# PEER block kernel: 40 rows of keys computed densely in place of 32, with the gating, the selections and the second products rearranged

**Profiler page.** The page is one execution under the profiler, slowest core; times in us unless marked ns, Lnnn a source line. Parts: engine busy times, 40 slices in busy tenths (PEclk is TensorE's granted clock), DMA queues, the critical chain, the costliest instruction groups (busy, mean ns, idle before and its releaser), DMA issues.

```text
span 1717.5 us, 18722 instructions
## 1 busy us (share of the span) xinstructions
PE 1334.3 (78%) x6900; PEld 937.9 (55%) x6900; DVE 1195.2 (70%) x2071; ACT 191.7 (11%) x401; POOL 878.8 (51%) x603
## 2 busy tenths in 40 slices
PE   6878997999999999974347676667776667777766
PEld 4437786887888888861013343434443434445532
DVE  7869898876599999997768788864453444434442
ACT  2013664002111111120000000000000000000000
POOL 3401232332244544546678888875555556455652
PEclk8999998999999999996767676788998889889988
DMA  9998887899798889969899999999999999999997
GB/s 380 421 420 312 319 328 296 363 422 364 301 367 344 305 347 386 351 261 393 327 378 372 367 402 386 393 377 407 389 416 403 408 385 408 404 379 405 404 368 307
DMA packets 108084, 633.90 MB, mean 369 GB/s; under 512 B 29130, under 2 KB 29386, under 8 KB 32458
## 3 DMA queue, kind: packets, MB, share of 16 engines
q0 software_dynamic: 73728, 397.69, 58.5%
q1 hardware_dynamic: 34272, 235.09, 34.3%
HBM read 769.84 MB, written 2.10 MB: 449 GB/s over the span
## 4 chain that ended last, share of the span: by engine, by line
DMA 29%; PE 25%; DVE 17%; POOL 15%; issue 13%; ACT 1%; POOLq 0%; DVEq 0%; SPq 0%; ACTq 0%
DMA ada_ring<-in_peer_u,lru_sq 21%; PE ps L830 13%; PE ps L626 9%; DVE ada_ring L1257 6%; DMA ada_ring<-in_w_ada 5%; POOL ada_ring L567 5%; DVE ada_ring L1623 3%; POOL w_ring L589 3%; POOL hT L589 2%; POOL mixedT L589 2%; POOL keys_sb L589 2%; DMA ada_ring<-in_peer_v,sqsum 1%; POOL mixer L589 1%; DMA w_ring<-in_w_chunks 1%; PE ps L798 0%
## 5 line engine op out<-in xcount | busy, mean ns | idle before, releaser
L567 POOL DMA_INDIRECT ada_ring<-in_peer_u,lru_sq x230 | 385.0, 1674 | 362.6 <-DVE picks L1623 286.0
L1623 DVE CUSTOM_DVE_ANT_0 ada_ring<-ada_ring,first 128x2048 f32<-128x2048 f32 x128 | 290.1, 2290 | 308.1 <-DMA ada_ring<-in_peer_u,lru_sq 308.1
L927 PE MATMUL ps<-keys_sb,mixer 128*32 128x512 f32 x248 | 158.7, 801 | 158.7 <-DMA w_ring<-in_peer_v,sqsum 158.7
L1623 DVE CUSTOM_DVE_ANT_0 ada_ring<-ada_ring,silu_row 128x2048 f32<-128x2048 f32 x102 | 230.2, 2288 | 62.7 <-DMA ada_ring<-in_peer_u,lru_sq 62.7
L927 PE MATMUL ps<-hT,mixer 128*32 128x512 f32 x496 | 158.8, 799 | 145.3 <-DMA mixedT<-in_peer_v,sqsum 145.3
L1257 DVE CUSTOM_DVE_ANT_0 ada_ring<-ada_ring,silu_row 128x2048 f32<-128x2048 f32 x96 | 226.4, 2369 | 31.6 <-DMA ada_ring<-in_w_ada 30.6
L895 PE MATMUL ps<-mixer,w_ring 128*128 128x256 f32 x1024 | 229.4, 382 | 5.8 <-DVE x2T L1663 5.8
L895 PEld LDWEIGHTS ps<-mixer,w_ring 128*128 128x128 f32 x1024 | 192.0, 190 | 50.4 <-issue 18.0
L626 PE MATMUL ps<-hT,w_ring 128*128 128x256 f32 x960 | 214.8, 384 | 3.2 <-DMA w_ring<-in_w_chunks 2.4
L626 PEld LDWEIGHTS ps<-hT,w_ring 128*128 128x128 f32 x960 | 183.1, 193 | 30.2 <-DMA w_ring<-in_w_chunks 2.8
L927 PEld LDWEIGHTS ps<-hT,mixer 128*32 128x32 f32 x496 | 39.6, 141 | 244.6 <-issue 244.6
(11 more groups left out here) (262 smaller groups left out, 1697.8 us busy)
## 6 DMA issues: line engine op xcount, KB each, us to landing
ada_ring<-in_w_ada SPq DMA_DIRECT2D x96, 1024.0 KB, 9.0
w_ring<-in_dense SPq DMA_DIRECT2D x55, 1024.0 KB, 8.9
w_ring<-in_w_chunks SPq DMA_DIRECT2D x48, 1024.0 KB, 9.4
w_ring<-in_w_qkv SPq DMA_DIRECT2D x16, 640.0 KB, 11.1
mixer<-in_dense SPq DMA_DIRECT2D x9, 1024.0 KB, 9.1
ada_ring<-in_peer_u,lru_sq POOLq DMA_INDIRECT x230, 12.7
x2T<-in_xT SPq DMA_DIRECT2D x1, 2048.0 KB, 8.1
first<-in_gates SPq DMA_DIRECT2D x1, 1024.0 KB, 14.2
```

What stands on the lines that cost most here:

```text
L567: g.indirect_dma_start(u_rows[u_slot(n)], None, peer_u, bass.IndirectOffsetOnAxis(ap=u_idx[:, n:n + 1], axis=0), bounds_check=NKEY * NKEY ...
L927: last = mm(bank[ACC_BANKS[q]][g_ * GROUP:(g_ + 1) * GROUP, :], value_w[w % 2][:, at_:at_ + GROUP], v_rows[quad_set(k) * 4 + g_][:, q * 51 ...
L1623: v.tensor_tensor_reduce(u_rows[slot], u_rows[slot], h_token[t], 1.0, 0.0, ALU.mult, ALU.add, dots[t][:, m:m + 1]).then_inc(s_u_used, 1)
```

**Old kernel.**

- median of 3 runs: 1725.51 us (1721.47 to 1733.69)
- the profiled execution: time / span: 1719.41 us / 1717.5 us
- PE busy: 1334.3 us (78%)
- DVE busy: 1195.2 us (70%)
- GpSimd (POOL) busy: 878.8 us (51%)
- HBM read: 769.84 MB, 449 GB/s over the span
- dense slots loaded: 64, 1024 KB each

**Task.**

```python
def peer_ffn(t, w_q, sub_keys, u_tab, v_tab):          # t: 256 tokens x 2048
    q = (tf @ w_q).reshape(T, PEER_HEADS, 2, PEER_HALF)         # 8 heads
    s = jnp.einsum('thpd,hpnd->thpn', q, sub_keys)              # 128 keys per half
    sv, si = lax.top_k(s, PEER_TOPK)                            # 16
    cand_s = sv[:, :, 0, :, None] + sv[:, :, 1, None, :]
    cand_i = si[:, :, 0, :, None] * PEER_N_KEYS + si[:, :, 1, None, :]
    top_s, pos = lax.top_k(cand_s..., PEER_TOPK)
    idx = jnp.take_along_axis(cand_i, pos, axis=-1)             # of 128 * 128 experts
    g = jax.nn.softmax(top_s, axis=-1)
    ...
        act = jax.nn.gelu(jnp.einsum('cd,chkd->chk', xc, u_tab[ic]))
        w = gc * act
        return jnp.einsum('chk,chkd->cd', w, v_tab[ic])
```

**Change tried.** Forty rows of keys are computed densely. The arena gets a second part of 8 rows in the second slot of w_ring; the v tables of the second products come in halves of 512 KB that alternate in the first slot; gates and joins go by 8 tokens, with a join for each part of the arena; the selections from w = 8 on, with what follows them, come after later dot products; the quads start after 96 gathers of u. The host packs the dense tables by the same DENSE. Left out below are the ranges of small buffers, the points in the order at which indices and weights are turned over on PE, and the renumbered waits on s_join in expert_map and gain_rows.

```diff
@@ -43,16 +43,17 @@
 HEADS = PH * TT
 GROUP = 32
 SPLIT = 8
-DENSE = 32
+DENSE = 40
+MIXER_ROWS = 32
 FIRST_PICKED = float(DENSE * NKEY)
 ROWS_END = float(NKEY * NKEY)
 ROUND = 12582912.0
-GTOK = 16
+GTOK = 8
 GB = TOK // GTOK
 GATHERS = HEADS * TOPK
 QUADS = GATHERS // 4
-EARLY = 5 * TOPK
-TAIL_QUAD = 58
+EARLY = 6 * TOPK
+TAIL_QUAD = 54
 
 
 COLS = {}
...
@@ -136,7 +137,13 @@
 
     if n < 3:
         return 5 + n
-    return (n - 3) % 5 if n < DENSE else 1 + n % 2
+    return (n - 3) % 5 if n < 33 else (0, 1, 3, 4)[(n - 33) % 4]
+
+
+def downs_of(k):
+
+    a, b = (max(0, min(2 * DENSE, (m - DOWN_QUAD) * 5 // 2)) for m in (k, k + 1))
+    return range(a, b)
 
 
 def turn(slot_of, n):
...
@@ -167,17 +174,17 @@
 UNITS = 6
 FIRST_UNIT_CHUNK = 2
 EARLY_EXP = (5, 8, 11, 14)
-SELECT_DOTS = {7 * w - 5: w for w in range(1, HEADS)}
-UP_EXP = {1: 4, 5: 5, 9: 6, 13: 7, 18: 8, 22: 9, 27: 10, 31: 11}
-UP_GELU = {3: 0, 11: 1, 20: 2, 28: 3}
-HOT_DOTS = tuple(106 + 3 * b for b in range(GB))
-LAST_JOIN_DOT = 155
+SELECT_DOTS = {(7 * w - 5 if w < PH else 54 + 11 * (w - PH) if w < 12 else 97 + 7 * (w - 12)): w for w in range(1, HEADS)}
+UP_EXP = {1: 4, 5: 5, 9: 6, 13: 7, 18: 8, 24: 9, 30: 10}
+UP_GELU = {3: 0, 9: 1, 17: 2, 26: 3}
+HOT_DOTS = tuple(122 + 3 * b for b in range(GB // 2))
+LAST_JOIN_DOT = 171
 DOWN_DOTS = tuple(quad_after(DOWN_QUAD + 8 * j + 7) + 4 for j in range(3))
-INDEX_OUT = {54 + 12 * w: w for w in range(HEADS)}
-INDEX_IN = {66 + 12 * w: w for w in range(HEADS)}
-NORM_DOTS = {max(8 * w - 2, w + 1): w for w in range(HEADS)}
-WEIGHTS_OUT = {max(18 + 16 * w, 68 + 12 * w): w for w in range(HEADS - 1)}
-WEIGHTS_IN = {max(21 + 16 * w, 78 + 12 * w): w for w in range(HEADS - 1)}
+INDEX_OUT = {(54, 68)[w] if w < 2 else 70 + 12 * w: w for w in range(HEADS)}
+INDEX_IN = {(66, 82)[w] if w < 2 else min(82 + 12 * w, 255): w for w in range(HEADS)}
+NORM_DOTS = {(max(8 * w - 2, w + 1) if w < PH else 60 + 11 * (w - PH) if w < 12 else 104 + 7 * (w - 12)): w for w in range(HEADS)}
+WEIGHTS_OUT = {max(18 + 16 * w, 84 + 12 * w): w for w in range(HEADS - 1)}
+WEIGHTS_IN = {min(94 + 12 * w, 254): w for w in range(HEADS - 1)}
 
 
 
...
@@ -226,17 +233,24 @@
...
 
-        arena = mixer[:, 0:DENSE * TOK].rearrange("p (b t) -> p b t", b=DENSE)
+        arena = mixer[:, 0:MIXER_ROWS * TOK].rearrange("p (b t) -> p b t", b=MIXER_ROWS)
+        arena_rest = w_ring[:, 1, :].rearrange("p (b t) -> p b t", b=DENSE - MIXER_ROWS)
+
+        def arena_row(n):
+
+            return arena[:, n, :] if n < MIXER_ROWS else arena_rest[:, n - MIXER_ROWS, :]
+
         u_rows = [ada_ring[:, i, :] for i in range(4)] + halves_of(mixedT[:, :, :])
-        v_rows = [keys_sb[:, :], mixer[:, DENSE * TOK:DENSE * TOK + D], w_ring[:, 2, :], w_ring[:, 3, :]] \
+        v_rows = [keys_sb[:, :], mixer[:, MIXER_ROWS * TOK:MIXER_ROWS * TOK + D], w_ring[:, 2, :], w_ring[:, 3, :]] \
             + halves_of(hT[:, :, :]) + halves_of(mixedT[:, :, :]) + u_rows[0:4]
-        d_rows = [mixer[:, DENSE * TOK:DENSE * TOK + D]] + [w_ring[:, i, :] for i in range(4)] \
+        d_rows = [mixer[:, MIXER_ROWS * TOK:MIXER_ROWS * TOK + D]] + [w_ring[:, i, :] for i in range(4)] \
             + [mixer[:, i * D:(i + 1) * D] for i in (0, 1, 3)]
-        EXTRA = DENSE * TOK + D
+        d_half = [w_ring[:, 0, i * D // 2:(i + 1) * D // 2] for i in range(2)]
+        EXTRA = MIXER_ROWS * TOK + D
         value_w = [mixer[:, EXTRA + i * 512:EXTRA + (i + 1) * 512] for i in range(2)]
...
                 for i in range(2)]
...
         hot2 = [first[:, D + i * 1024:D + (i + 1) * 1024].rearrange("p (n b) -> p n b", n=8) for i in range(2)]
 
...
...
@@ -476,13 +491,18 @@
                         sp.dma_start(d_rows[d_slot(m)], dense[m]).then_inc(s_d[d_slot(m)], 16)
                 if n == 1:
                     sp.dma_start(keysT, keys.rearrange("p (c n) -> p c n", c=2 * PH)).then_inc(s_keys, 16)
-            for n in range(4, 2 * DENSE):
+            for n in range(4, DENSE):
 
                 if n < 8:
                     sp.wait_ge(s_w_used, 4 * KC - WSLOTS + n - 4 + 1)
                 else:
                     sp.wait_ge(s_d_used, last_user(d_slot, n) + 1)
                 sp.dma_start(d_rows[d_slot(n)], dense[n]).then_inc(s_d[d_slot(n)], 16)
+            for n in range(2 * DENSE):
+
+                sp.wait_ge(s_d_used, DENSE - 1 if n < 2 else DENSE + n - 1)
+                sp.dma_start(d_half[n % 2], dense[DENSE + n // 2][:, n % 2 * (D // 2):(n % 2 + 1) * (D // 2)]
+                             ).then_inc(s_half[n % 2], 16)
             for t in range(TT):
                 for n in range(4):
 
...
@@ -847,14 +867,12 @@
                 if b == 0:
                     pe.wait_ge(s_upgelu, DENSE)
                 if b >= 2:
-                    pe.wait_ge(s_join, b - 1)
-                for half in range(2):
-                    pe.wait_ge(s_hot, 2 * b + half + 1)
-                    for n in range(8):
-                        at_ = (half * 8 + n) * DENSE
-                        last = mm(bank[DENSE_BANKS[b % 2]][:, at_:at_ + DENSE], hot2[half][:, n, :],
-                                  hot1[half][:, n, :], start=True, stop=True)
-                    last.then_inc(s_gps2, 1)
+                    pe.wait_ge(s_join, 2 * (b - 1))
+                pe.wait_ge(s_hot, b + 1)
+                for n in range(8):
+                    last = mm(bank[DENSE_BANKS[b % 2]][:, n * DENSE:(n + 1) * DENSE], hot2[b % 2][:, n, :],
+                              hot1[b % 2][:, n, :], start=True, stop=True)
+                last.then_inc(s_gps2, 1)
 
             def second_h(q):
 
...
@@ -882,22 +900,19 @@
             def down_pair(n):
 
                 j, pair = divmod(n, DENSE // 2)
-                m = DENSE + n // 2
                 if n == 0:
-                    pe.wait_ge(s_join, GB)
+                    pe.wait_ge(s_join, 2 * GB)
                     pe.wait_ge(s_gain, 4)
                 if pair == 0 and j:
                     pe.wait_ge(s_down, 4 * j)
-                if n % 2 == 0:
-                    pe.wait_ge(s_d[d_slot(m)], 16 * turn(d_slot, m))
+                pe.wait_ge(s_half[n % 2], 16 * (n // 2 + 1))
                 for x in range(2):
                     for c in range(4):
                         last = mm(bank[DENSE_BANKS[c // 2]][:, c % 2 * TOK:(c % 2 + 1) * TOK],
-                                  d_rows[d_slot(m)][:, (n % 2 * 2 + x) * 512 + c * P:(n % 2 * 2 + x) * 512 + (c + 1) * P],
-                                  arena[:, 2 * pair + x, :], start=(pair == 0 and x == 0 and c % 2 == 0),
+                                  d_half[n % 2][:, x * 512 + c * P:x * 512 + (c + 1) * P],
+                                  arena_row(2 * pair + x), start=(pair == 0 and x == 0 and c % 2 == 0),
                                   stop=(pair == DENSE // 2 - 1 and x == 1), skip_group_check=True)
-                if n % 2:
-                    last.then_inc(s_d_used, 1)
+                last.then_inc(s_d_used, 1)
 
             def x2_rows(n):
 
...
@@ -963,21 +978,21 @@
                     row_weight((k + 3) // 4)
                 if k in (50, 54):
                     row_weight((k + 2) // 4)
-                if k == TAIL_QUAD:
+                if k == 4 * HEADS - 6:
                     row_weight(HEADS - 1)
                 if (k + 7) % 4 == 0 and (k + 7) // 4 < HEADS:
                     row_index((k + 7) // 4)
-                if 0 <= k - GATE_QUAD < GB:
-                    gate_batch(k - GATE_QUAD)
+                if 0 <= k - GATE_QUAD < GB // 2:
+                    for b in (0, 1):
+                        gate_batch(2 * (k - GATE_QUAD) + b)
                 if k in MAP_QUADS:
                     expert_map(MAP_QUADS.index(k))
                 if k == GAIN_QUAD:
                     pe.wait_ge(s_adacol, 4)
                     for q in range(4):
                         gain_rows(q)
-                if 0 <= k - DOWN_QUAD < DENSE:
-                    for n in (0, 1):
-                        down_pair(2 * (k - DOWN_QUAD) + n)
+                for n in downs_of(k):
+                    down_pair(n)
                 if k in (X2_QUAD, X2_QUAD + 1):
                     for n in (0, 1):
                         x2_rows(2 * (k - X2_QUAD) + n)
...
@@ -1159,7 +1174,7 @@
 
             def up(n):
                 act.wait_ge(s_d_used, n + 1)
-                fn(arena[:, n, :], bank[DENSE_BANKS[n % 2]][:, 0:TOK], ACT.Gelu_apprx_tanh).then_inc(s_upgelu, 1)
+                fn(arena_row(n), bank[DENSE_BANKS[n % 2]][:, 0:TOK], ACT.Gelu_apprx_tanh).then_inc(s_upgelu, 1)
 
             def second_h(q):
                 act.wait_ge(s_second, q + 1)
...
@@ -1209,16 +1224,18 @@
             for q in range(4):
                 second_h(q)
             dots_gelu(4)
+            gate_exp(11)
             gate_exp(12)
+            dots_gelu(5)
             gate_exp(13)
-            dots_gelu(5)
             gate_exp(14)
+            dots_gelu(6)
             gate_exp(15)
-            for w in range(6, HEADS):
```

(57 more changed lines are left out.)

**After the run.** Change in run time: +2.8%.

| kernel | median us | range | against before |
|---|---|---|---|
| before | 1727.1 | 1721.5 to 1733.7 | |
| after | 1774.5 | 1772.3 to 1779.1 | 1.0276 [1.0247, 1.0305] |

The change makes the kernel 47 us slower. The forecast was 1720 us with a range of 1697 to 1740 us. The profiled execution of before took 1719.4 us, 8 us less than the median of the timed ones, that of after 1776.2 us; a difference of the two traces is therefore some 10 us too large in all. The kernel before was timed again beside the experiments: 1727.2 us (11 launches) beside the first four, 1726.0 us (7 launches) beside the last two. The ratios given are those on record with their 95% intervals; the quotient of two medians can differ from them by up to 0.002.

The account below looks back on a forecast made before the run. After 538 us it took PE to bound the first products, POOL's gather issue the gate stretch, bytes the late stretch. 56 + 2 - 49 - 8 = about +1 us; with a possible 18 us gain weighed at a third, 1720 us, range 1697 to 1740.

Parts of the forecast that it names:

- First products, 56 us on the path: First products, 538 to 765 us: PE busy at 7.0 us per row, so eight more rows add 56 us.
- Gathers get lighter by 6.25% of a full row set, to 0.711 MB each: All 512 gathers: eight of 128 rows out takes each from 0.777 to about 0.711 MB, 33.5 MB less together.
- Nothing saved in the stretch of the gates: Gate stretch, 900 to 1125 us: POOL gives about one gather per 2.0 us, however few bytes, so nothing is saved.
- 2 us lost there: Gate stretch: more joins and wider one-hots on DVE may cost 0 to 5 us; 2 us in the sum.
- 8 us saved ahead of it: Between 765 and 900 us, ahead of the gate stretch: perhaps 8 us saved.
- DVE's added work for the gates: Gate stretch: more joins and wider one-hots add 10 to 15 us to DVE's 187 of 225 us.
- The late stretch saves 49 us: Late stretch to the end, bound by bytes: 233 MB become 213 MB, saving 49 us at 398 GB/s.
- the third half: Late stretch: the third half per quad has only two slots, but PE has over a quarter free; no cost given.
- the only way to a gain: Gate stretch follows bytes as well: 7 MB more, 18 us, come off, about 1703 us; weighed at a third.
- The way to a loss, the small buffer: Late stretch: only two slots for the third half per quad; no size given; slower by over 1% 0.14.

**Why the forecast was wrong.**

**The main cause of the 47 us is that eight more rows of first products lengthen the path by 58 us, as forecast, while the late stretch, from the last quad (25) ahead of the second products to the end, saves nothing where 49 us were forecast, mostly because the tables of the second products, loaded in halves of 512 KB, have only two slots and are used three halves to a quad in every second quad.** In the traces the first quad comes 58 us later, the way from there to quad 25 is 6 us shorter, and the late stretch is 5 us longer: 57 us, some 10 too many, as the profiled execution of before was a quick one. Each cost was also measured by taking it off the kernel after (1774.5 us). With 15 of 16 products left out for each of the eight added rows it took 1751.3 us, 23 less. With four slots of 512 KB in place of two it took 1754.3 us, 20 less. With two slots of 1 MB in the same room it took 1745.0 us, 9 less again; of these the shorter packets account for about 5. On the other side, lighter gathers alone are worth 31 us (the kernel before with the experts of eight key rows neither gathered nor computed: 1696.3 us). Of 47 + 31 = 78 us the three costs make 52; they come from different kernels and need not add. The other 26 us were not measured by themselves. The 16.8 MB of added tables would take 42 us at 398 GB/s, an estimate, some of it under PE's work; that they are the rest is not shown.

**First products, 56 us on the path: right in size.** Eight rows at 7.0 us were forecast, and the first quad came 58 us later. Why they cost that was told too simply, as PE's time alone. PE was the limit, with no idle time before any product. But with 15 of 16 of the added products cut out, the quad came only 28 us earlier, since the eight loads and 16 further gathers then took the time at a DMA share of 0.94 to 0.96. DMA is the next limit of this stage, close behind.

**Gathers get lighter by 6.25% of a full row set, to 0.711 MB each: near.** It was 0.720 MB, 29.1 MB in all in place of 33.5: the picks do not fall evenly on the rows of keys.

**Nothing saved in the stretch of the gates, 2 us lost there, 8 us saved ahead of it: the sum came true, by luck.** From the first quad to quad 25 it took 355 us against 361, 6 less as forecast. But up to quad 9, where the gates begin, it took 7 us more (141 in place of 134 us), and from there 14 us less (214 in place of 228 us). That bytes save nothing in the gates' stretch is right: with lighter gathers and nothing else changed it took 232 us in place of 228, though the rate fell from 379 to 344 GB/s. A stretch can show DMA at 0.98 and still be bound by the engine that issues the gathers. What made it shorter after the change was that POOL's instructions took 1.59 us each in place of 1.70 (179.81 us for 113, 193.37 us for 114). The change also moved selections to later dot products; which part of the new order did it was not tested. DVE's added work for the gates, forecast at 10 to 15 us, was 13 us.

**The late stretch saves 49 us: this step failed.** It took 587 us in place of 582. The forecast counted bytes at an unchanged rate, as the stretch was "really bound by bytes", and set the third half aside, because PE had over a quarter of the stretch free. The bytes came off, 16 MB in place of 20, which would be 40 us at an unchanged rate. But the rate over the stretch fell from 392 to 362 GB/s. Free PE time was no answer to the third half: its load can start only when the first has been used, takes 7.4 to 9.1 us, and PE, which works in order, stands still meanwhile. From quad 25 to 1700 us PE waited 77.0 us for halves, in 43 waits of up to 5.3 us. The products with the gathered rows of v, a quad at a time, came late, and POOL stood 77.9 us before gathers of v whose slots PE had not yet freed, against 7.4 us before. The same two slots at two halves per quad, in the kernel before, cost 4.5 us of waits. Four slots removed the waits for halves, and the stretch took 561 us; with whole rows as well it took 550 us, at 384 GB/s. That is 32 us less than before, where 49 were forecast.

Where the rate was lost is worth a look, as PE's waits did little harm for most of the stretch: up to 1600 us DMA stayed at 0.99 and 392 GB/s. It fell when the gathers of u ran out, to 0.90, 0.74 and 0.70. The change starts the quads after 96 gathers of u in place of 80, so 44 gathers of v are left behind the last of u in place of 20, and these can go no faster than PE frees their slots. PE was late by then: its last second products began at 1726 us, and with whole rows in two slots of 1 MB at 1690 us. What of the loss is due to the later start of the quads was not tested, as no run moved it back. Even with whole rows, DMA was at 0.91 from 1650 to 1700 us and at 0.70 from there to the end, which may be the rest of the gap. And where lighter gathers were the only change, the late stretch shrank by 25 us, while the 13 MB that it moved less would be 33 us at 392 GB/s.

**Which way it could go.** The forecast named only the way to a gain, that the gates' stretch follows bytes. It did not. The time given for that way, 1703 us, does not follow from the forecast's own terms either: 1725.5 + 1 - 18 is 1708 us. The way to a loss, the small buffer, had been seen and given no price. A chance of 0.14 for slower was small for a change that puts the wait for a load onto an engine that works in order.

On packets, the Trainium skill, DMA: Bandwidth & Descriptors, section "Why small descriptors are slow", gives a fixed overhead of about 3 cycles per packet at 32 bytes a cycle. Worked out from that, as an estimate, two packets of 4 KB cost 1% more than one of 8 KB. This case's traces show 5% per byte (41.8 against 39.8 us of engine time per MB, beside the gathers at a DMA share of 0.98 and above), and the measurement decides.

**What to carry to other kernels.**

Count a prefetch buffer against the largest number of its pieces that one visit of an in-order engine uses, not against the engine's idle share. Here three halves in every second visit, through two slots, cost 77.0 us of waits on an engine that was to be over a quarter free; two halves in each visit cost 4.5 us. Look at the end of a stretch by itself: waits that a full DMA queue hides come out when one kind of transfer runs out and the rest depends on the engine that waited. A saving of bytes is worth only what the stretches bound by bytes let through. Before applying a rate, look in each stretch for an engine without waits, here the queue that issues gathers: 29.1 MB less would be 73 us at 398 GB/s, and gave 31 us where they were the only change.

**What the runs showed of the hardware.**

The issue of one gather on the GpSimd queue takes 0.99 us when no longer DVE instruction runs beside it, and about twice that beside a DVE product of two operands in SBUF. In the trace of before, 226 of the 512 gathers had no DVE instruction of more than 0.3 us beside them, and took 0.99 us in the median and 1.17 us at most. The 245 that such instructions overlapped for more than 0.9 us in all had a median of 1.91 us. Three instructions from the timeline before (start, length, engine):

```profile
1237.58 2.29 DVE L1623 CUSTOM_DVE_ANT_0 ada_ring<-ada_ring,first 128x2048 f32<-128x2048 f32 x1
...
1238.82 1.91 POOL L567 DMA_INDIRECT ada_ring<-in_peer_u,lru_sq  x1 [0.31 <-issue]
...
1241.03 0.99 POOL L589 DMA_INDIRECT hT<-in_peer_v,sqsum  x1 [0.30 <-issue]
```

In the gates' stretch before, DVE is 81% busy and a gather takes 1.70 us and a gap of 0.3 us, which leaves POOL no other idle time; in the late stretch, with DVE 43% busy, POOL is busy for 320 of 582 us. The Trainium skill, SBUF — State Buffer, section "Who interferes with whom", has a DVE instruction with two SBUF inputs contend with a GpSimd instruction that reads SBUF. The trace agrees: the gathers read their indices from SBUF, and take 1.91 in place of 0.99 us. The same section infers for tensor_tensor that it does not stall the generation of descriptors. For the custom product here, also with both inputs in SBUF, the issue of the gather as a whole was held up, and the measurement decides.

A gather's row whose index is out of bounds still costs the DMA engines a little. With the experts of eight more key rows skipped and nothing else changed, 29.1 MB less were gathered, 3,552 rows of 8 KB. The queue had the same 73,728 packets, with 3,554 more under 512 bytes (32,684 in place of 29,130). Its packets took 56.2% of 1695.6 us on 16 engines in place of 58.5% of 1717.5 us, 829 us of engine time less, which is 0.23 us per row. With 48,546 of 65,536 rows fetched before, this gives, as an estimate, 0.31 us of engine time for a row that is fetched and at most 0.07 us for one that is skipped.
